# A hybrid decoder layer on eight cores: 24 projection units multiply the high part of the weights with both parts of the activations in one 512-column matmul

### What does this kernel compute?

```python
def hybrid_layer(x, g_pre, g_post, w_in, w_conv, sinks, w_proj_conv, w_proj_attn, w_out):
    h = rmsnorm(x, g_pre)
    proj = jnp.einsum('btd,de->bte', h, w_in)
    xc, bg, cg, zc, q, k, v, za, ga, gb = jnp.split(proj, SPLIT_IDX, axis=-1)
    ua = jax.nn.silu(zc) * short_gated_conv(xc, bg, cg, w_conv)   # B * causal conv of width 3 (C * x)
    ya = jnp.einsum('btc,cd->btd', ua, w_proj_conv)
    ...   # rope on q and k; v split into heads
    ub = jax.nn.silu(za) * sliding_window_attention(q, k, v, sinks)
    yb = jnp.einsum('bta,ad->btd', ub, w_proj_attn)
    merged = jax.nn.sigmoid(ga) * ya + jax.nn.sigmoid(gb) * yb
    y = jnp.einsum('btd,de->bte', merged, w_out)
    return x + rmsnorm(y, g_post)
```

### Which lines change?

In the units for B and z of CONV (16 units) and in all of ZA (8), the 24 matmuls of 256 columns become 8 of 512 columns and 8 of 256. The two parts of the activations now stand in one tile, so that one matmul of the high weights takes the 256 low columns and the 256 high ones and writes them to the two halves of a bank; the low weights times the high activations go to the first half. VectorE then adds the halves with a reduction into SBUF. ScalarE no longer copies z out of PSUM. Each ZA unit now has a bank of its own (before, two shared one), and the sigmoid, the gate and the split behind ZA come one or two units later in the order of their engines. The diff, cut to its core:

```diff
--- before.py
+++ after.py
@@ -55,7 +55,7 @@
 USE_KV, USE_Q = 0, TILES
 USE_CONV = USE_Q + 2 * TT
 USE_ZA = USE_CONV + 4 * KT
-USE_GATES = USE_ZA + KT // 2
+USE_GATES = USE_ZA + KT
 USE_YAB = USE_GATES + 4 * TT
 USE_MERGED = USE_YAB + 4 * TT
 
@@ -80,8 +80,7 @@
         w_raw = sbuf("w_raw", [P, RAW_PAIRS, 2, COLS])
         w_hi = sbuf("w_hi", [P, BUFS, COLS], F32R)
         w_lo = sbuf("w_lo", [P, BUFS, COLS], F32R)
-        h_hi = sbuf("h_hi", [P, KT, HALO + T], F32R)
-        h_lo = sbuf("h_lo", [P, KT, HALO + T], F32R)
+        h_both = sbuf("h_both", [P, 2, KT, HALO + T], F32R)
         x_rows = sbuf("x_rows", [P, TT, D])
         qu = sbuf("qu", [P, HEADS, T], F32R)
         kk = sbuf("kk", [P, KVH, 2, HALO + T], F32R)
@@ -125,7 +124,7 @@
 
         flat_gates = gates[:, :, :, :].rearrange("p m t d -> p (m t) d")
         x_normed_rows = flat_gates[:, 0:TILES, :]
-        za_sig = gates[:, 1, 1, :].rearrange("p (a n) -> p a n", a=2)
+        za_sig, za_rows = (gates[:, 1, t, :].rearrange("p (a n) -> p a n", a=2) for t in (1, 0))
         gpre_wide = prob[:, 0, :, :].rearrange("p h k -> p (h k)").rearrange("p (c n) -> p c n", n=P)
         gpost = prob[:, 1, :, :].rearrange("p h k -> p (h k)")
         halo_rows = zc[:, 0:SLABS, :].rearrange("p a n -> p (a n)")
@@ -135,6 +134,7 @@
         rotated_q = [att_rows[:, 0, :], att_rows[:, 1, :], conv_rows[:, 2, :], conv_rows[:, 3, :]]
         rotated_k, rotate_tmp = att_rows[:, 3, :], att_rows[:, 2, :]
         ub_hi, ub_lo = qu[:, 0:KT, :], qu[:, KT:2 * KT, :]
+        h_lo, h_hi = h_both[:, 0, :, :], h_both[:, 1, :, :]
         m_hi, m_lo = h_hi[:, :, 0:T], h_lo[:, :, 0:T]
 
 
@@ -166,6 +166,10 @@
 
         def bank(use):
             return ring_ps[:, use % RING, :]
+
+        def bank_parts(use):
+
+            return bank(use).rearrange("p (a n) -> p n a", a=2)
 
         def y_bank(half, t):
             return side_ps[:, TT * half + t, :]
@@ -216,12 +220,15 @@
         o_added = sem("o_added")
         conv_c_ready = sem("conv_c_ready")
         tap_done = sem("tap_done")
+        conv_bg_ready = sem("conv_bg_ready")
         conv_gated = sem("conv_gated")
         z_sig = sem("z_sig")
         ua_mixed = sem("ua_mixed")
         ua_hi_ready = sem("ua_hi_ready")
         ua_ready = sem("ua_ready")
+        za_summed = sem("za_summed")
         za_sig_ready = sem("za_sig_ready")
+        za_gate_ready = sem("za_gate_ready")
         ub_gated = sem("ub_gated")
         ub_hi_ready = sem("ub_hi_ready")
         ub_ready = sem("ub_ready")
@@ -307,6 +314,19 @@
                     for n, (w, moving) in enumerate(((lo, h_hi), (hi, h_lo), (hi, h_hi))):
                         ins = nc.tensor.matmul(dst, w[:, kt, :], moving[:, kt, cols],
                                                start=kt == 0 and n == 0, stop=kt == KT - 1 and n == 2)
+                ins.then_inc(unit_done, 1)
+
+            def wide_unit(unit, use):
+
+                wait_weights(unit)
+                wait_bank(use)
+                hi, lo = parts(unit, KT)
+                own = slice(HALO, HALO + T)
+                for kt in range(KT):
+                    both = (bank(use).rearrange("p (a n) -> p a n", a=2), hi[:, kt, :], h_both[:, :, kt, own])
+                    small = (bank(use)[:, 0:T], lo[:, kt, :], h_hi[:, kt, own])
+                    for n, (dst, w, moving) in enumerate((small, both) if kt else (both, small)):
+                        ins = nc.tensor.matmul(dst, w, moving, start=kt == 0 and n == 0, stop=kt == KT - 1 and n == 1)
                 ins.then_inc(unit_done, 1)
 
             def slab(unit, s, t, dst, a_hi, a_lo, cols):
@@ -472,18 +492,16 @@
             for unit in range(CONV, ZA):
                 c, which = divmod(unit - CONV, 4)
                 use = USE_CONV + unit - CONV
-                wait_bank(use)
-
-                before = 2 if which < 2 else 0
-                feature_unit(unit, bank(use)[:, 0:T + before], slice(HALO - before, HALO + T))
+                if which < 2:
+                    wait_bank(use)
+                    feature_unit(unit, bank(use)[:, 0:T + 2], slice(HALO - 2, HALO + T))
+                else:
+                    wide_unit(unit, use)
                 if unit in (CONV + 2, CONV + 3):
                     transpose_q(TT + unit - CONV - 2)
                 attention(unit)
             for unit in range(ZA, GATES):
-                pair, k = divmod(unit - ZA, 2)
-                if k == 0:
-                    wait_bank(USE_ZA + pair)
-                feature_unit(unit, bank(USE_ZA + pair)[:, k * T:(k + 1) * T], slice(HALO, HALO + T))
+                wide_unit(unit, USE_ZA + unit - ZA)
                 attention(unit)
             for unit in range(GATES, YAB):
                 group, s = divmod(unit - GATES, SLABS)
@@ -617,15 +635,13 @@
                     if c >= 2:
                         act.wait_ge(tap_done, TAPS * (c - 1))
                     copy(conv_c[:, c % 2, :], bank(use)[:, 0:T + 2]).then_inc(bank_free[use % RING], 1)
-                if which == 3:
-                    wait_unit(unit)
-                    copy(zc[:, c, :], bank(use)[:, 0:T]).then_inc(bank_free[use % RING], 1)
 
             def za_sigmoid(pair):
-                wait_unit(ZA + 2 * pair + 1)
+                act.wait_ge(za_summed, 2 * pair + 2)
                 if pair >= 2:
                     act.wait_ge(ub_gated, pair - 1)
-                nc.scalar.activation(za_sig[:, pair % 2, :], bank(USE_ZA + pair), ACT.Sigmoid).then_inc(za_sig_ready, 1)
+                nc.scalar.activation(za_sig[:, pair % 2, :], za_rows[:, pair % 2, :], ACT.Sigmoid)\
+                    .then_inc(za_sig_ready, 1)
 
             def attention_hi(pair):
                 act.wait_ge(ub_gated, pair + 1)
@@ -693,8 +709,8 @@
                         probs_hi(u)
                 if CONV <= last < ZA:
                     conv_evacuate(last)
-                if ZA <= last < GATES and (last - ZA) % 2 == 1:
-                    za_sigmoid((last - ZA) // 2)
+                if ZA + 3 <= now < GATES + 2 and (now - ZA) % 2 == 1:
+                    za_sigmoid((now - ZA - 3) // 2)
                 if GATES <= last < YAB and (last - GATES) % SLABS == SLABS - 1:
                     gate_sigmoids((last - GATES) // SLABS)
                 if now in (Y + 2, Y + 3):
@@ -708,8 +724,8 @@
                         move_o(u)
                     if behind == 2:
                         exps(u)
-                if ZA + 3 <= now < GATES + 3 and (now - ZA) % 2 == 1:
-                    attention_hi((now - ZA - 3) // 2)
+                if ZA + 4 <= now < GATES + 4 and (now - ZA) % 2 == 0:
+                    attention_hi((now - ZA - 4) // 2)
                 if GATES + 1 <= now < GATES + 1 + SLABS:
                     z_sigmoid(now - GATES - 1)
                 if GATES + 2 <= now < GATES + 2 + SLABS:
@@ -845,6 +861,9 @@
                 nc.vector.tensor_add(att[HD:P, tiles, cols], o_ps[HD:P, 1:UNIT_HEADS:2, :], otmp[HD:P, :, :])\
                     .then_inc(o_added, 1)
 
+            def sum_parts(dst, use):
+                return nc.vector.tensor_reduce(dst, bank_parts(use), mybir.AxisListType.X, ALU.add)
+
             def conv_step(unit):
                 c, which = divmod(unit - CONV, 4)
                 use = USE_CONV + unit - CONV
@@ -863,12 +882,15 @@
                                                        conv_y[:, :], ALU.mult, ALU.add).then_inc(tap_done, 1)
                 if which == 2:
                     wait_unit(unit)
+                    sum_parts(conv[:, c, :], use).then_inc(free, 1)
+                    dve.wait_ge(free, use // RING + 1)
                     dve.wait_ge(tap_done, TAPS * (c + 1))
-                    mult(conv[:, c, :], bank(use)[:, 0:T], conv_y[:, :]).then_inc(free, 1)
+                    mult(conv[:, c, :], conv[:, c, :], conv_y[:, :]).then_inc(conv_bg_ready, 1)
                 if which == 3:
-
+                    wait_unit(unit)
+                    sum_parts(zc[:, c, :], use).then_inc(free, 1)
                     dve.wait_ge(free, use // RING + 1)
-                    dve.wait_ge(bank_free[(use - 1) % RING], (use - 1) // RING + 1)
+                    dve.wait_ge(conv_bg_ready, c + 1)
                     mult(conv[:, c, :], conv[:, c, :], zc[:, c, :]).then_inc(conv_gated, 1)
 
             def conv_mix(pair):
@@ -881,12 +903,22 @@
                 dve.wait_ge(ua_hi_ready, pair + 1)
                 minus(ua_lo[:, tiles, :], conv[:, tiles, :], f32(ua_hi[:, tiles, :])).then_inc(ua_ready, 1)
 
+            def za_sum(unit):
+                pair, k = divmod(unit - ZA, 2)
+                use = USE_ZA + unit - ZA
+                wait_unit(unit)
+                if pair >= 2:
+                    dve.wait_ge(za_gate_ready, pair - 1)
+                sum_parts(za_rows[:, pair % 2, k * T:(k + 1) * T], use)\
+                    .then_inc(bank_free[use % RING], 1)
+                dve.wait_ge(bank_free[use % RING], use // RING + 1).then_inc(za_summed, 1)
+
```

(16 more changed lines are left out.)

### What does the profiler show before the change?

The page is one execution under the profiler, slowest core; times in us unless marked ns, Lnnn a source line. Parts: engine busy times, 40 slices in busy tenths (PEclk is TensorE's granted clock), DMA queues, the critical chain, the costliest instruction groups (busy, mean ns, idle before and its releaser), DMA issues.

```text
span 308.8 us, 4710 instructions; the slowest of 8 cores (305.0 to 308.8 us)
## 1 busy us (share of the span) xinstructions
PE 295.2 (96%) x1845; PEld 267.3 (87%) x1845; DVE 213.3 (69%) x367; ACT 174.0 (56%) x299; POOL 4.4 (1%) x18
## 2 busy tenths in 40 slices
PE   7589999989999999999999999999999999999992
PEld 5389887989999999999999999888888888888881
DVE  1466969899958768696969498985544557556615
ACT  3625464548757677777777777685454334433420
POOL 1000000000000000000000000000000000000001
PEclk9959999999999999999999999999999999999999
DMA  6953665543635343444334363564645465463003
GB/s 159 355 199 125 191 231 181 214 139 107 202 137 213 126 171 138 139 136 138 136 138 154 136 249 134 158 252 166 255 146 239 160 206 202 136 206 136 0 2 136
DMA packets 8661, 51.31 MB, mean 166 GB/s; under 512 B 1344, under 2 KB 1600, under 8 KB 3008
## 3 DMA queue, kind: packets, MB, share of 16 engines
q1 hardware_dynamic: 8640, 51.02, 46.9%
HBM read 49.96 MB, written 1.05 MB: 165 GB/s over the span
## 4 chain that ended last, share of the span: by engine, by line
PE 83%; DVE 8%; DMA 3%; ACT 2%; issue 2%; SPq 1%; DVEq 0%; POOLq 0%; POOL 0%; ACTq 0%
PE ring_ps L308 33%; PE ring_ps L318 31%; PE side_ps L318 7%; DVE w_lo L730 3%; DMA x_rows<-x 3%; PE side_ps L426 2%; PE side_ps L412 2%; PE side_ps L401 2%; PE ring_ps L369 2%; PE ring_ps L363 1%; DVE att L727 1%; DVE qu L730 1%; PE side_ps L350 1%; DVE h_lo L730 1%; ACT kk L528 1%
## 5 line engine op out<-in xcount | busy, mean ns | idle before, releaser
L730 DVE TENSOR_TENSOR w_lo<-w_raw,w_hi 128x1024 fp32r<-128x1024 f32 x90 | 109.2, 1220 | 28.7 <-ACT w_hi L528 28.3
L528 ACT ACTIVATE w_hi<-w_raw 128x1024 fp32r<-128x1024 f32 x90 | 94.0, 1056 | 55.3 <-PE ring_ps L318 44.4
L308 PE MATMUL ring_ps<-h_hi,w_lo 128*128 128x256 f32 (+1 forms) x320 | 91.1, 285 | 0.0
L308 PE MATMUL ring_ps<-h_hi,w_hi 128*128 128x256 f32 (+1 forms) x320 | 90.3, 282 | 0.0
L308 PE MATMUL ring_ps<-h_lo,w_hi 128*128 128x256 f32 (+1 forms) x320 | 90.3, 282 | 0.0
L308 PEld LDWEIGHTS ring_ps<-h_lo,w_hi 128*128 128x128 f32 x320 | 60.8, 190 | 0.3
L308 PEld LDWEIGHTS ring_ps<-h_hi,w_lo 128*128 128x128 f32 x320 | 60.8, 190 | 0.3
L308 PEld LDWEIGHTS ring_ps<-h_hi,w_hi 128*128 128x128 f32 x320 | 60.8, 190 | 0.0
L318 PE MATMUL ring_ps<-w_hi,h_lo 128*128 128x512 f32 x96 | 37.5, 391 | 0.0
L318 PE MATMUL ring_ps<-w_lo,h_hi 128*128 128x512 f32 x96 | 37.4, 389 | 0.0
L318 PE MATMUL ring_ps<-w_hi,h_hi 128*128 128x512 f32 x96 | 37.4, 389 | 0.0
(11 more groups left out here) (111 smaller groups left out, 389.3 us busy)
## 6 DMA issues: line engine op xcount, KB each, us to landing
w_raw<-weights SPq DMA_DIRECT2D x44, 1024.0 KB, 4.8
w_raw<-weights SPq DMA_DIRECT2D x2, 512.0 KB, 8.7
x_rows<-x SPq DMA_DIRECT2D x2, 512.0 KB, 9.6
out<-zc SPq DMA_DIRECT2D x4, 256.0 KB, 2.2
zc<-x SPq DMA_DIRECT2D x1, 512.0 KB, 3.4
prob<-g_post SPq DMA_DIRECT2D x1, 512.0 KB, 6.1
mask<-masks SPq DMA_DIRECT2D x1, 384.0 KB, 10.4
rope<-tables SPq DMA_DIRECT2D x1, 192.0 KB, 10.1
```

The source lines that it names most:

```text
L308: ins = nc.tensor.matmul(dst, w[:, kt, :], moving[:, kt, cols], start=kt == 0 and n == 0, stop=kt == KT - 1 and n == 2)
L528: return nc.scalar.activation(dst, src, ACT.Copy)
L730: return nc.vector.tensor_tensor(dst, a, b, ALU.subtract)
```

### How long did it take before?

| what | value |
|---|---|
| time, median of 3 runs | 310.71 us (310.28 to 310.86) |
| the profiled execution, its own time | 310.66 us |
| its span on the slowest core | 308.8 us |
| spans of the 8 cores | 305.0 to 308.8 us |
| granted TensorE clock, mean of the core's span | 0.982 of full |
| PE busy | 295.2 us (96%) |
| PEld (weight loads) busy | 267.3 us (87%) |
| DVE busy | 213.3 us (69%) |
| ACT busy | 174.0 us (56%) |
| chain that ended last | PE 83%, DVE 8%, DMA 3%, ACT 2%, issue 2% |
| of it, line 308 (the 40 units of CONV and ZA) | PE 33% |

### Faster or slower?

Faster: a run takes 0.55% less time than it did.

The kernel took 308.65 us in the median of 6 runs (308.36 to 308.90), against 310.20 us of the kernel before (6 runs). The ratio is 0.9945, 95% interval 0.9932 to 0.9958, so about 1.7 us less (the two medians differ by 1.55 us). The profiled execution took 308.5 us; its spans are 303.8 to 306.7 us.

A forecast was written before the change was run, and what follows sets the result against it. The prediction took TensorE to set the pace where the change acts: 310.7 us, less 2.5 us of fixed matmul costs, plus 0.2 us of new waits, gives 308.4 us, 8 times in 10 between 307.4 and 310.4 us.

The forecast's parts named there:

- TensorE sets the pace where the change acts: From 120 to 136 and 184 to 200 us, TensorE is busy without a gap at full granted clock.
- 0.013 us for each pair that was joined: Changed units: two narrow matmuls cost 0.240 us, one wide 0.227; 0.10 us less per unit, 2.5 us over 24 units.
- 0.2 us of new waits of TensorE behind ZA: Behind ZA VectorE has only 1.7 us of 16 free but runs up to three units ahead; 0.2 us allowed.
- 0.69 us for a reduction over 512 elements: VectorE's 24 reductions add 16.6 us, 1.4 us per group of four CONV units, absorbed by 2.8 us of idle time.
- The strongest way to the other side: Reductions take 1.23 us; ZA adds 9.8 us to VectorE, TensorE waits some 4 us for low weights and banks: 312.0 us.

### Why was the prediction right, and which term was off?

The prediction was 308.4 us, in a range of 307.4 to 310.4 us; the kernel took 308.65 us, with a ratio of 0.9945 (0.9932 to 0.9958) to the kernel before. That the two times lie within 0.3 us is in part luck. The sum started from 310.7 us, the median of three runs; with six runs the kernel before has 310.20 us. The forecast gain was 2.3 us and the measured one about 1.7 us.

**What bounds the kernel.** The prediction said that TensorE sets the pace where the change acts. That was right. In the stretch of the 40 units that stream activations past loaded weights (CONV, the 32 units of the convolution, and ZA, the 8 of the attention gate), TensorE is busy without a gap from 72 to 188 us, before and after, at the full granted clock (1.00); the stretch went from 137.9 to 136.1 us on every core, and what follows it took 117.6 to 118.0 us in both.

**The main cause.** The gain is the fixed cost of matmuls that no longer exist. A matmul of 256 columns took 0.120 us from start to start and one of 512 columns 0.227 us: twice the columns for less than twice the time, and the columns in all stay the same. With the wide matmuls cut in two again, and all the rest of the change kept, the stretch was 137.86 to 137.94 us and the time 0.9994 (0.9980 to 1.0007) of the kernel before. That takes back all of the gain, so neither the copies that ScalarE lost nor the later order of the gates adds to it. The Trainium skill, TensorE: Matmul & The Clock Gate, section "Wait — 56ns, not 53.3ns?", puts the fixed cost at about 2.5 ns behind N columns at 2.4 GHz. By that, 192 fewer matmuls would give an estimated 0.5 us. Here the two steps alone give 2 x 120 - 227 = 13 ns for each matmul, and the measurement decides.

**The term that was mis-sized.** The prediction took 0.013 us for each pair that was joined, 2.5 us in all, by steps measured among matmuls of one width. The stretch gave 1.8 us. A pair of one wide and one narrow matmul was forecast at 0.347 us and took 0.350 us in the mean: the wide step 0.233 us and not 0.227, the narrow one 0.117 us and not 0.120. So a joined pair saved 0.010 us; 192 of them, less the 0.12 us of the wait told below, make the 1.8 us. In about half of the units the pairs settled at 0.347 us as forecast; in the others they came as 0.351, 0.361 and 0.349 us in turn. The usual unit of CONV that does not follow transposes so saved 0.07 us and not 0.10. It is not the two separate pieces that the wide matmul reads: with 512 adjacent columns its step was still 0.233 us. It is the neighbourhood. With every matmul of these units made wide, steps were 0.227 us wherever no narrow matmul stood near, but the first four to nine behind narrower ones were still long, and the stretch fell only to 135.1 us. Putting the narrow ones of a unit together brought less than 0.1 us: the wide steps fell to 0.231 us, as the run of seven is hardly longer than that tail, and the narrow ones rose to 0.119 us. What inside TensorE makes this tail, and why some units settle and others do not, was not isolated, nor whether the 13 ns belong to the matmul or to its weight load, as both fell away together.

**The waits.** The prediction allowed 0.2 us of new waits of TensorE behind ZA. There were none there. Instead, a wait that was there before, for the low part of q early in CONV, grew from 0.95 to 1.07 us, as TensorE came to it 0.1 us earlier and VectorE did not. That took 0.12 us of the gain.

**VectorE.** The prediction took 0.69 us for a reduction over 512 elements and said that waits would absorb it. Measured were 0.68 us and, in the middle of CONV, a wait of VectorE for the high probabilities of 1.3 us where it had been 3.0. The Trainium skill, VectorE: DVE Perf Modes, section "The perf-mode tier table", has this reduction without any faster mode; the trace agrees, as the reduction's 0.68 us is about the 0.69 us of a product of 512 elements from a bank. With a copy of one half in place of the sum (0.42 us) the stretch stayed at 135.96 to 136.09 us, and VectorE's idle time ahead of the low probabilities grew from 7.9 to 12.9 us. So the 16 us of added work cost nothing here. At one place nothing was left over: TensorE starts the scores at 89 us only 0.10 us after VectorE is done with the low probabilities that they wait for, where the kernel before had 0.39 us. When the all-wide kernel came there earlier, TensorE waited some 0.15 us.

**The strongest way to the other side.** The prediction said that reductions as long as 1.23 us would use up VectorE's lead and cost some 4 us, for 312.0 us. With each reduction done twice, 1.37 us, the kernel took 313.1 us: the stretch and what follows grew by 3.9 us against the changed kernel. The price was about right; the condition did not hold. The place was right in part: 2.1 us fell behind the last unit of ZA and 1.8 us in the stretch itself, nearly all of it a single wait early in CONV. The reason was right in part as well: the prediction named low weights and banks, but this wait and the longest behind ZA (0.9 us) ended with the low probabilities, which VectorE finished 0.10 and 0.06 us before TensorE went on.

### What carries over to other kernels?

When matmuls share their stationary operand, join them up to a full bank, and price it by the steps from start to start at both widths, not by busy times; columns stay, fixed costs go. Count in that wide matmuls near narrow ones get only part of it: 0.010 us a pair here, of the 0.013 us that the steps among equals give. The other engine's added work is free only as long as its waits cover it at the tightest place: here 0.68 us for each unit was hidden, and 1.37 us turned the gain of 1.7 us into a loss of over 3 us, beginning at the place with no time left over.

### What did the runs show of the hardware?

- A step was 0.120 us at 256 columns and 0.227 us at 512 at the full granted clock, so 256 more columns add 0.107 us and about 0.013 us of either step does not depend on the columns.
- Behind narrower matmuls, the first four to nine steps of 512 columns were 0.224 to 0.243 us, then 0.227 us.
- With wide and narrow matmuls in turn, a wide step was 0.233 us and a narrow one 0.117 us in the mean.
- 512 columns in two pieces of 256, 3072 elements apart, streamed as fast as adjacent ones: 0.233 us in the mean with either.
